# A transformer block on 8 cores: pooling tiles aligned with a carry of 16 columns, and squares added in pairs ahead of the sum over partitions

## What was changed

The input of all four chunks becomes one tile `hall` of 2048 + 8 columns, the last 8 being the right neighbour's first columns, scaled by the edge flag. The main matmuls of chunk `cc` read columns 512 cc + 8 to 512 cc + 520, so that a pooling tile ends 8 columns beyond its chunk. Its first 16 columns come from the tile of the chunk before, through the carry `ucar`; for the first chunk alone they are made with eight matmuls of 16 columns. The halo tile shrinks to that chunk's, and its copies move from GpSimd to VectorE. In the second norm, VectorE adds the squares of blocks j-1 and j for every odd j, and only the sum goes through the matmul against ones. `fcon` and some tiles move to other addresses.

```diff
-    hal = T.tile(kb(206), [128, 4, 8, 16], BF16, "hal")
-    hT = [T.tile(OH + i * 8192, [128, 8, 512 if i < 4 else 256], BF16, "hT%d" % i) for i in range(5)]
+    hal = T.tile(kb(206), [128, 8, 16], BF16, "hal")
+    hall = T.tile(OH, [128, 8, TOWN + 8], BF16, "hall")
...
+    hT = [hall[:, :, i * 512:(i + 1) * 512] for i in range(4)] + [T.tile(OH + 8 * (TOWN + 8) * 2, [128, 8, 256], BF16, "hT4")]
...
-            T.op("pool", lambda e, src=src, side=side: e.tensor_copy(out=hal[:, cc, :, 8 * side:8 * side + 8], in_=src),
-                 reads=[(k0, k) for k in range(8)], writes=[("hal", cc, side)], cost=0.3)
+        T.op("dve", lambda e: e.tensor_scalar(out=hal[:, :, 0:8], in0=hT[4][:, :, 120:128], scalar1=pedg[:, 0:1], scalar2=None, op0=ALU.mult),
+             reads=kx + [("fcon",)], writes=[("hal", 0)], cost=0.15)
+        T.op("dve", lambda e: e.tensor_copy(out=hal[:, :, 8:16], in_=hT[0][:, :, 0:8]), reads=[("hT0", k) for k in range(8)],
+             writes=[("hal", 1)], cost=0.15)
+        T.op("dve", lambda e: e.tensor_scalar(out=hall[:, :, TOWN:TOWN + 8], in0=hT[4][:, :, 128:136], scalar1=pedg[:, 1:2], scalar2=None,
+                                              op0=ALU.mult), reads=kx + [("fcon",)], writes=[("hall", "r")], cost=0.15)
...
-            T.op("pe", lambda e, j=j: e.matmul(ps[b], lhsT=wpl[:, j, gi * 128:(gi + 1) * 128], rhs=hT[cc][:, j, :],
+            T.op("pe", lambda e, j=j: e.matmul(ps[b], lhsT=wpl[:, j, gi * 128:(gi + 1) * 128], rhs=hall[:, j, 512 * cc + 8:512 * cc + 520],
                                                start=(j == 0), stop=(j == 7)),
-                 reads=[("wpl",), ("hT%d" % cc, j)], writes=[PS(b)], inc=(j == 7))
-        copy_any(u[:, 8:520], ps[b], [PS(b)], [(un, "m")], 0.6, 0.68)
-        b2 = fbank()
-        for j in range(8):
-            T.op("pe", lambda e, j=j: e.matmul(ps[b2][:, 0:16], lhsT=wpl[:, j, gi * 128:(gi + 1) * 128], rhs=hal[:, cc, j, :],
-                                               start=(j == 0), stop=(j == 7)),
-                 reads=[("wpl",), ("hal", cc, 0), ("hal", cc, 1)], writes=[PS(b2)], inc=(j == 7), cost=0.05)
-        for side in range(2):
...
+                 reads=[("wpl",), ("hT%d" % cc, j), ("hT%d" % (cc + 1), j) if cc < 3 else ("hall", "r")], writes=[PS(b)], inc=(j == 7))
+        copy_any(u[:, 16:528], ps[b], [PS(b)], [(un, "m")], 0.6, 0.68)
+        if cc == 0:
+            b2 = fbank()
+            for j in range(8):
+                T.op("pe", lambda e, j=j: e.matmul(ps[b2][:, 0:16], lhsT=wpl[:, j, gi * 128:(gi + 1) * 128], rhs=hal[:, j, :],
+                                                   start=(j == 0), stop=(j == 7)),
+                     reads=[("wpl",), ("hal", 0), ("hal", 1)], writes=[PS(b2)], inc=(j == 7), cost=0.05)
+            copy_any(u[:, 0:16], ps[b2][:, 0:16], [PS(b2)], [(un, 0)], 0.23, 0.2)
+        else:
+            copy_any(u[:, 0:16], ucar[:, gi, :], [("ucar", gi)], [(un, 0)], 0.23, 0.17)
+        if cc < 3:
+            copy_any(ucar[:, gi, :], u[:, 512:528], [(un, "m")], [("ucar", gi)], 0.23, 0.17)
...
@@ second norm, at the end of c2_unit
+        if j % 2:
+            q0, q1 = sq2[(j - 1) % 4], sq2[j % 4]
+            T.op("dve", lambda e: e.tensor_tensor(out=q1[:], in0=q0[:], in1=q1[:], op=ALU.add),
+                 reads=[("sqr%d" % ((j - 1) % 4),), ("sqr%d" % (j % 4),)], writes=[("sqr%d" % (j % 4),)], cost=0.4)
 
     def ss_mm(cc, j):
+        if j % 2 == 0:
+            return
         b = 6 + cc % 2
-        T.op("pe", lambda e: e.matmul(ps[b], lhsT=ones[:], rhs=sq2[j % 4][:], start=(j == 0), stop=(j == 7)),
+        T.op("pe", lambda e: e.matmul(ps[b], lhsT=ones[:], rhs=sq2[j % 4][:], start=(j == 1), stop=(j == 7)),
```

More of the change, by code:

```diff
@@ L314, in kb @@
         return SB_BASE + int(x * 1024)
-    OH, OQ, OK = kb(7.25), kb(43.25), kb(75.25)
+    OH, OQ, OK = kb(7.125), kb(43.25), kb(75.25)
     c = SB_BASE
@@ L320, in build_program @@
     ones = T.tile(c, [128, 128], BF16, "ones"); c += 256
-    fcon = T.tile(c, [128, NFC], F32, "fcon"); c += 768
+    fcon = T.tile(kb(206.25), [128, NFC], F32, "fcon")
+    ucar = T.tile(c, [128, 4, 16], F32, "ucar"); c += 256
     esrep = T.tile(c, [128, NH], F32, "esrep"); c += 64
@@ L327, in build_program @@
     rdt = [T.tile(c + 32 * i, [128, 4], F32, "rdt%d" % i) for i in range(2)]; c += 64
-    assert c <= kb(3.25), c
+    assert c <= kb(3.125), c
     bones, permm, masks, ident = cmt[:, 0, :], cmt[:, 1, :], cmt[:, 2:6, :], cmt[:, 6, :]
@@ L332, in build_program @@
     cTf, sinkf = fcon[:, 154:170], fcon[:, 170:186]
-    hcT = T.tile(kb(3.25), [128, 8, CTX], BF16, "hcT")
+    hcT = T.tile(kb(3.125), [128, 8, CTX], BF16, "hcT")
     m1f = [T.tile((OQ, kb(197.75), kb(189.75), OQ + 24576, OQ + 8192, OQ + 16384, kb(165.75), kb(137.75))[i], [128, 8, 2, 128], F32, "m1f%d" % i)
@@ L340, in build_program @@
     ropf = T.tile(kb(207), [128, 200], F32, "ropf")
-    hal = T.tile(kb(206), [128, 4, 8, 16], BF16, "hal")
-    hT = [T.tile(OH + i * 8192, [128, 8, 512 if i < 4 else 256], BF16, "hT%d" % i) for i in range(5)]
+    hal = T.tile(kb(206), [128, 8, 16], BF16, "hal")
+    hall = T.tile(OH, [128, 8, TOWN + 8], BF16, "hall")
+    for i in range(4):
+        T.tiles.append(("hT%d" % i, OH, 8 * (TOWN + 8) * 2))
+        T.olds["hT%d" % i] = []
+    hT = [hall[:, :, i * 512:(i + 1) * 512] for i in range(4)] + [T.tile(OH + 8 * (TOWN + 8) * 2, [128, 8, 256], BF16, "hT4")]
     kT = T.tile(OK, [128, 2, TEXT], BF16, "kT")
@@ L838, in build_program, with halo @@
     uix = [0]
-    def halo(cc):
-        for side in range(2):
[L842 to L845, removed]
-            T.op("pool", lambda e, src=src, side=side: e.tensor_copy(out=hal[:, cc, :, 8 * side:8 * side + 8], in_=src),
-                 reads=[(k0, k) for k in range(8)], writes=[("hal", cc, side)], cost=0.3)
+    def halo():
+        kx = [("hT4", k) for k in range(8)]
+        T.op("dve", lambda e: e.tensor_scalar(out=hal[:, :, 0:8], in0=hT[4][:, :, 120:128], scalar1=pedg[:, 0:1], scalar2=None, op0=ALU.mult),
[4 more added lines that the diff above has]
+                                              op0=ALU.mult), reads=kx + [("fcon",)], writes=[("hall", "r")], cost=0.15)
     wpt = []
@@ L887, in pl_proj @@
+        if cc < 3:
+            copy_any(ucar[:, gi, :], u[:, 512:528], [(un, "m")], [("ucar", gi)], 0.23, 0.17)
         w = 2 << gi
-        uk = [(un, x) for x in ("m", 0, 1)]
+        uk = [(un, x) for x in ("m", 0)]
         cur, ck = u, uk
@@ L1097, in build_program @@
     fill[4] = [QS[1][4], M2[12], QS[1][5], M2[13], QS[1][6], M2[14], QS[1][7], M2[15]] + [qk_tail, two, R(3)] + \
-        [lambda: [halo(c) for c in range(4)]]
+        [halo]
     fill[5] = [lambda: (dot_fin(0), dot_fin(2))] + CP + KV3
@@ L1112, in build_program @@
         if ui == 8:
-            mg0 = [T.tile(OH + 4 * 8192, [128, 4, 512], BF16, "mg0a"), T.tile(kb(3.25), [128, 4, 512], BF16, "mg0b")]
+            mg0 = [T.tile(kb(39.25), [128, 4, 512], BF16, "mg0a"), T.tile(kb(3.125), [128, 4, 512], BF16, "mg0b")]
             csc = [T.tile(kb(181.75 + 2 * i), [128, 512], F32, "csc%d" % i) for i in range(4)]
```

## What the kernel has to compute

```python
POOL_WINDOWS = (2, 4, 8, 16)        # one window for each of 4 groups of 128 channels

def multiscale_pool(u, pool_w, pool_scale):      # u = pooling columns of h @ w_in, (B, 4096, 512)
    ...
    for g, w in enumerate(POOL_WINDOWS):
        lo = jnp.clip(t - w // 2, 0, S)
        hi = jnp.clip(t + w // 2, 0, S)
        win_sum = cs_g[:, hi] - cs_g[:, lo]
        pooled.append(win_sum / (hi - lo).astype(jnp.float32)[None, :, None])
    diff = jnp.stack(pooled, axis=2) - ug
    ...

def rms_norm(x, g):
    y = xf * lax.rsqrt(jnp.mean(xf * xf, axis=-1, keepdims=True) + EPS)
    ...

def reference(...):
    ...
    x_next = x + g1 * mix
    h = modulate(rms_norm(x_next, norm2_g[l]), sh2, sc2)
    x = x_next + g2 * ((silu(a) * b) @ w_down)     # a, b = halves of h @ w_up
```

## The kernel as it stood

| what | value |
|---|---|
| median of 3 runs | 1080.58 us (1079.15 to 1082.57) |
| the profiled execution | 1080.32 us |
| its span, slowest of 8 cores | 1078.8 us (1071.2 to 1078.8) |
| TensorE matmul busy | 998.0 us, 93% |
| VectorE busy | 496.0 us, 46% |
| ScalarE busy | 479.2 us, 44% |
| GpSimd busy | 206.2 us, 19% |
| chain that ended last | TensorE 83%, DMA 8%, VectorE 4%, ScalarE 2% |

### Its profile

One profiled execution on the slowest core, in us unless ns is written; L12 is line 12 of the kernel. 1 busy time (PEld: TensorE's weight loads), 2 busy tenths in 40 slices (PEclk: granted clock), 3 DMA queues, 4 the chain that ended last, 5 costly groups with the idle time before them and its releaser, 6 DMA issues.

```text
span 1078.8 us, 15270 instructions; the slowest of 8 cores (1071.2 to 1078.8 us)
## 1 busy us (share of the span) xinstructions
PE 998.0 (93%) x6204; PEld 472.2 (44%) x6318; DVE 496.0 (46%) x920; ACT 479.2 (44%) x634; POOL 206.2 (19%) x241
## 2 busy tenths in 40 slices
PE   1476978899999999999999999999999999999998
PEld 0232543444444444445444444444444444444443
DVE  2369786665655566644225631224422224322244
ACT  3458778668887878764226761110011110011100
POOL 1022343555434545311120000000000000000000
PEclk9668988999999999999999999999999999999999
DMA  9974467644444545920772033221042220022034
GB/s 237 299 221 118 79 109 116 99 80 56 63 66 63 87 62 83 164 48 2 233 208 46 1 69 59 40 40 20 1 88 39 39 39 1 1 39 40 1 140 173
DMA packets 24503, 90.82 MB, mean 84 GB/s; under 512 B 2672, under 2 KB 3568, under 8 KB 20976
## 3 DMA queue, kind: packets, MB, share of 16 engines
q0 software_dynamic: 16416, 53.71, 30.4%
q1 hardware_dynamic: 8016, 36.11, 9.5%
HBM read 135.14 MB, written 8.39 MB: 133 GB/s over the span
## 4 chain that ended last, share of the span: by engine, by line
PE 83%; DMA 8%; DVE 4%; ACT 2%; issue 1%; POOL 1%; SPq 0%; POOLq 0%; DVEq 0%; ACTq 0%
PE psall L1245 27%; PE psall L977 18%; PE psall L1259 14%; PE psall L1180 5%; PE psall L590 4%; PE psall L783 4%; PE psall L813 3%; PE psall L870 3%; DMA xstc<-ctxT 2%; DMA m1f<-mod 2%; DMA wpl<-w_pl 1%; DMA m2w<-mod 1%; ACT pT L786 1%; PE psall L827 1%; PE psall L719 1%
## 5 line engine op out<-in xcount | busy, mean ns | idle before, releaser
L1245 PE MATMUL psall<-h2T,wu 128*128 128x512 bf16 x1380 | 303.2, 379 | 1.8 <-DMA wu<-w_up_p 0.4
L1245 PEld LDWEIGHTS psall<-h2T,wu 128*128 128x128 bf16 x1408 | 137.7, 98 | 166.7 <-DMA wu<-w_up_p 0.8
L1248 ACT ACTIVATE sil<-psall 128x512 f32<-128x512 f32 x88 | 52.4, 596 | 341.0 <-PE psall L1245 341.0
L1249 DVE TENSOR_TENSOR actT<-psall,sil 128x512 bf16<-128x512 f32 x88 | 60.8, 691 | 237.6 <-PE psall L1245 236.3
L786 ACT ACTIVATE pT<-psall 128x1024 bf16<-128x1024 f32 x160 | 159.8, 1022 | 23.1 <-PE psall L783 23.0
L1259 PE MATMUL psall<-actT,wd 128*128 128x512 bf16 x690 | 151.7, 379 | 0.7
L1262 DVE SCALAR_TENSOR_TENSOR xacc<-psall,dotc,xacc 128x512 f32<-128x512 f32 x96 | 72.1, 751 | 80.1 <-PE psall L1259 78.5
L1259 PEld LDWEIGHTS psall<-actT,wd 128*128 128x128 bf16 x704 | 68.9, 98 | 83.1
L977 PE MATMUL psall<-hT,rg 128*128 128x512 bf16 x310 | 73.7, 380 | 1.2 <-issue 0.6
L365 POOL DMA_DIRECT2D wu<-w_up_p x22 | 11.8, 534 | 286.4 <-PE psall L1245 285.9
L791 DVE TENSOR_TENSOR pT<-pT,cmt 128x1024 bf16<-128x1024 bf16 x64 | 50.7, 792 | 25.4 <-ACT pT L786 25.2
(11 more groups left out here) (176 smaller groups left out, 1274.2 us busy)
## 6 DMA issues: line engine op xcount, KB each, us to landing
rg<-w_c POOLq DMA_DIRECT2D x60, 256.0 KB, 4.0
wu<-w_up_p POOLq DMA_DIRECT2D x22, 512.0 KB, 5.0
m1f<-mod SPq DMA_DIRECT2D x8, 1024.0 KB, 29.3
m2w<-mod POOLq DMA_DIRECT2D x16, 512.0 KB, 6.6
xacc<-xT SPq DMA_DIRECT2D x4, 2048.0 KB, 9.6
out<-xacc SPq DMA_DIRECT2D x32, 256.0 KB, 2.3
cw<-w_c POOLq DMA_DIRECT2D x6, 768.0 KB, 17.7
xsta<-xT SPq DMA_DIRECT2D x2, 2048.0 KB, 14.7
```

Of the source, the lines that this page charges most:

```text
L1245: T.op("pe", lambda e, k=k, ab=ab: e.matmul(ps[bs + ab], lhsT=wu[us][:, ab, k, :], rhs=h2T[:, k, cc * 512:(cc + 1) * 512], start=(k == 0), ...
L1248: T.op("act", lambda e: e.activation(out=sil[si][:], in_=ps[bs], func=AF.Silu), reads=[PS(bs)], writes=[slk], tab="si")
L1249: T.op("dve", lambda e: e.tensor_tensor(out=actT[:, fi, cc * 512:(cc + 1) * 512], in0=ps[bs + 1], in1=sil[si][:], op=ALU.mult), reads=[PS( ...
```

## Timing with the edit

Faster: a run takes 0.6% less time than it did.

The changed kernel took 1073.95 us (median), beside 1080.24 us for the kernel before on the same chip: a ratio of 0.994, with a 95% interval of 0.993 to 0.995. That is 6.3 us less (1080.24 - 1073.95).

The account below looks back on a forecast made before the run. The prediction took TensorE to bound the kernel where the change acts. Removed matmuls, 3.4 us of narrow groups plus 3.5 us of sums, made 6.9 us off 1080.6, so 1073.7, told as 1073.5 us, range 1069.5 to 1077.5.

Parts of the forecast that it names:

- TensorE alone sets the pace where the change acts: Pooling tiles and second norm: TensorE busy 59.54 of 60 and 19.89 of 20 us, so only removed matmuls save time.
- Half the sums of squares, 16 x 0.217 = 3.5 us: Second norm: 16 of 32 sums of squares go, each worth 0.217 us of TensorE, 3.5 us less.
- The additions are off the path: Second norm: 16 VectorE additions of 0.4 us each, 6 us spread over 60 us, cost no time.
- Twelve narrow groups, 12 x 0.28 = 3.4 us: Pooling tiles: 12 of 16 groups of eight 16-column matmuls go, each holding TensorE 0.28 us, 3.4 us less.
- Side effects are nil: Small copies, reading across the chunk border and fewer PSUM banks in the pooling tiles: no effect on the time.
- The sum: Whole kernel: narrow groups and sums of squares together take off 6.9 us, from 1080.6 to 1073.7 us.
- The way to the other side: Norm stage and between attention units: delayed PSUM evacuations cost TensorE some 8 us, 1082 us; slower by over 0.3%: chance 0.03.

Follow-up runs that it names:

- the pooling part: The changed kernel with the second norm as before, eight sums of squares per chunk and no additions: 1076.99 us, 0.9973 of the kernel before.
- the squares part alone: The kernel before with the squares added in pairs on VectorE, four sums per chunk: 1076.32 us, 0.9972 of the kernel before.

## Afterwards

### Why the prediction was right

The main cause of the 6.3 us is TensorE's time for the matmuls that went: 16 sums of 512 columns took 3.5 us with them, and 12 narrow groups, of eight 16-column matmuls each, 2.5 us net (3.1 us of TensorE's busy time, less 0.6 us of new waits). With the narrow groups alone put back the stretch from the first pooling matmul to the first output-projection matmul went from 343.8 to 346.2 us (346.3 before). With all 32 sums made while the additions stayed, the stretch of the second norm, from the first output-projection matmul to the first up-projection matmul, went from 58.2 to 61.5 us (61.7 before). Each part alone gave about half: 0.9973 of the time before for the pooling part, 0.9972 for the squares.

**TensorE alone sets the pace where the change acts.** Right. In the changed kernel TensorE is busy 58.20 of 58.20 us in the stretch of the second norm and 342.49 of 343.80 us in the stretch of the pooling tiles, at a granted clock of 1.00 in both.

**Half the sums of squares, 16 x 0.217 = 3.5 us.** Right, and it is the slot that counts and not the 379 ns of a record, which overlaps the next. The stretch went from 61.7 to 58.2 us, also with this part alone (58.3); with two pairs added once more, eight sums fewer of which seven lie in that stretch, another 1.5 us came off it. The Trainium skill, page "TensorE: Matmul & The Clock Gate", section "Wait — 56ns, not 53.3ns?", has starts of warm 512-column matmuls 215.7 ns apart; this kernel agrees with 92 matmuls in 20 us, 217 ns each.

**The additions are off the path.** Right. They were estimated at 0.4 us and measured 418 ns; VectorE's busy time in the stretch of the second norm went from 37.6 of 61.7 us to 42.4 of 58.2, and with additions and all sums together TensorE still had no idle time there.

**Twelve narrow groups, 12 x 0.28 = 3.4 us.** The stretch of the pooling tiles gave 2.5 us, so this is the term that came out too large, with what was set against it at nothing. The 0.28 us was read at one group, from its start to that of the matmul of attention scores behind it. It holds 0.20 us for the eight narrow matmuls and 0.08 us for the step from 128-row matmuls to a 64-row one. With every narrow group doubled in the kernel before, in an otherwise unchanged order, the stretch grew by 3.1 us, 0.19 us a group, and not by the 4.5 us of the prediction's price. The Trainium skill, page "TensorE: Matmul & The Clock Gate", section "Wait — 56ns, not 53.3ns?", gives a floor of about 25 ns between the starts of matmuls, however few their columns; sixteen narrow ones in 0.40 us agree. By that floor a group of eight holds 8 x 25 ns = 0.2 us, an estimate that the doubled groups meet.

A group that goes is another matter, because the step may go or stay. Seven of the twelve stood behind a 128-row group, whose own step into the score matmul stays, and are worth 0.19 us each. Five stood between two pairs of score matmuls, took two steps with them, and are worth 0.40. Together that is 3.3 us by estimate, and TensorE's busy time fell by 3.1. So the price of 0.28 came near the sum by luck: it is no group's own price as reasoned, but about the mean of the two, 0.19 and 0.40.

**Side effects are nil.** This step did not hold, in TensorE's waits. Its idle time in the stretch of the pooling tiles rose from 0.7 to 1.3 us, with 0.5 us of it at one wait for a VectorE result of a query unit, and it was 0.3 us when the groups were put back. Of the 0.9 us by which the term was too large, 0.6 are these waits and 0.3 the price (3.1 us of busy time for 3.4). The waits come with the order that the scheduler finds; that a removal in an unchanged order would be free of them was not tried.

**The sum.** 6.9 us were forecast (1073.7 us, told as 1073.5), 6.3 measured (1073.95). The two stretches explain 2.5 + 3.5 = 6.0 us of it; the other 0.3 lies inside the interval of the ratio (0.993 to 0.995, that is 5.4 to 7.6 us). **The way to the other side**, evacuations held back for some 8 us by VectorE's added work and the new order, did not come about: the new order cost 0.6 us of waits, and the additions nothing.

### What to carry to other kernels

On a TensorE that is hardly ever idle, a removed matmul is worth the distance between starts and not its record: about 217 ns for 512 columns, about 25 ns for 16 columns (weight load of 96 ns and record of 169 ns notwithstanding), so a halo of thin matmuls is cheap and half a set of full sums dear. Read such a price with both neighbours, as the distance between them with the group less the distance without it: a narrow group was worth 0.19 us behind 128-row matmuls and 0.40 us between 64-row ones. Leave a few tenths of a microsecond for waits where a scheduler will find a new order. And where the cores of one kernel start their steady part over 8 us apart, compare stretches between matmuls that both kernels have; they told 0.2 us apart, where the seven times of the kernel before, taken beside the changed one, run from 1077.9 to 1082.6 us.

### What the runs showed of the hardware that was not expected

A matmul of 64 rows that follows 128-row matmuls starts 0.09 us later than a 128-row one would (1.82 against 1.73 us for the eight ahead of it; 0.48 against 0.40 us for sixteen narrow ones). The way back costs as much: a 128-row matmul starts 0.31 us after a pair of 64-row ones, and another such pair 0.22 us after it (from 248.82 to 249.13 us and from 248.60 to 248.82 in the kernel before). Whether it is the weight load that cannot be hidden, or the switch of rows itself, was not tried.

The length of a stretch is the same on all eight cores within 0.3 us, while the point at which the steady part begins differs by over 8 us between the cores of one execution (202.4 to 211.0 us in the changed kernel). The late cores are one of each pair 0/1, 2/3, 4/5 and 6/7: cores 0, 2, 5 and 7 before (208.2 to 210.8 us, the others 203.3 to 204.3), cores 1, 3, 4 and 6 in the changed kernel (207.7 to 211.0, the others 202.4 to 204.7). In all eight profiled executions it is one of each pair, not always the same one, and it alone waits for the DMA of its pooling weights, 1.1 to 2.3 us. What the two cores of a pair share that makes one late was not looked into. After one such wait, of 2.27 us, the granted clock was 0.50 for the next 3 us; after one of 2.21 us, in the kernel with the squares part alone, it stayed at 1.00.
